# The last step in an order of its own, one square moved, and three more units transposed by DMA

**Trace summary.** The page is one execution under the profiler, slowest core; times in us unless marked ns, Lnnn a source line. Parts: engine busy times, 40 slices in busy tenths (PEclk is TensorE's granted clock), DMA queues, the critical chain, the costliest instruction groups (busy, mean ns, idle before and its releaser), DMA issues.

```text
span 662.6 us, 14294 instructions; the slowest of 8 cores (660.0 to 662.6 us)
## 1 busy us (share of the span) xinstructions
PE 603.0 (91%) x4861; PEld 420.7 (63%) x4861; DVE 432.2 (65%) x769; ACT 402.0 (61%) x762; POOL 130.1 (20%) x162
## 2 busy tenths in 40 slices
PE   0169789979999999999999999999999999999994
PEld 0158466556767767676767776767676767676741
DVE  0285255856858585858597767677777777767664
ACT  2125666565758475757677676767676767666640
POOL 6034010403131111111122413020202020202010
PEclk9999889989999999999999999999999999999997
DMA  8999997583939475423236989432223232210001
GB/s 147 207 198 171 206 193 147 130 176 83 182 86 175 92 133 96 128 64 96 65 96 114 187 152 171 112 96 64 96 65 96 65 96 65 66 49 33 33 33 63
DMA packets 41219, 75.01 MB, mean 113 GB/s; under 512 B 26292, under 2 KB 26420, under 8 KB 39228
## 3 DMA queue, kind: packets, MB, share of 16 engines
q0 software_dynamic: 6624, 31.98, 29.9%
q1 hardware_dynamic: 34524, 42.11, 23.0%
HBM read 79.07 MB, written 17.83 MB: 146 GB/s over the span
## 4 chain that ended last, share of the span: by engine, by line
PE 81%; DMA 11%; ACT 3%; DVE 2%; issue 2%; POOL 1%; ACTq 0%; DVEq 0%; POOLq 0%; SPq 0%
PE ps L416 33%; PE ps L496 16%; PE ps L427 9%; DMA sb_WA<-w_q 6%; PE ps L463 6%; PE ps L479 6%; PE ps L385 2%; PE ps L402 2%; DMA sb_Wout<-w_out 2%; DMA sb_xres<-xin 2%; PE ps L440 1%; PE ps L448 1%; PE ps L436 1%; ACT sb_PT L807 1%; PE ps L371 1%
## 5 line engine op out<-in xcount | busy, mean ns | idle before, releaser
L416 PE MATMUL ps<-sb_hT,sb_WA 128*128 128x256 bf16 x1920 | 222.6, 274 | 3.1 <-ACT sb_sg L750 2.0
L416 PEld LDWEIGHTS ps<-sb_hT,sb_WA 128*128 128x128 bf16 x1920 | 187.7, 98 | 28.6 <-issue 3.8
L807 ACT ACTIVATE sb_PT<-ps 128x512 bf16<-128x512 f32 x204 | 114.6, 587 | 16.8 <-PE ps L463 16.4
L1396 POOL COPY sb_Kz<-sb_Kn 64x1536 bf16<-64x1536 bf16 (+1 forms) x40 | 56.0, 1399 | 212.4 <-DVE sb_Kn L1036 209.9
L1408 POOL TENSOR_TENSOR sb_rden<-sb_rden,sb_sg 128x512 f32<-128x512 f32 x34 | 39.3, 1156 | 231.7 <-ACT sb_rden L816 231.7
L496 PE MATMUL ps<-sb_Wout,sb_yTa 128*128 128x512 bf16 x272 | 71.5, 386 | 5.8 <-DVE sb_yTa L1112 4.6
L463 PE MATMUL ps<-sb_Qz,sb_Kz 128*128 128x256 bf16 x408 | 69.7, 274 | 7.1 <-ACT sb_PT L807 7.0
L496 PE MATMUL ps<-sb_Wout,sb_yTm 128*128 128x512 bf16 x272 | 71.0, 384 | 0.0
L427 PE MATMUL ps<-sb_WA,sb_hT 128*128 128x512 bf16 x272 | 65.5, 384 | 0.0
L1124 DVE TENSOR_TENSOR ps<-ps,sb_gate_bc 128x512 f32<-128x512 f32 x68 | 47.2, 693 | 25.4 <-PE ps L496 25.4
L1087 DVE SCALAR_TENSOR_TENSOR sb_Qz<-ps,sb_cols,sb_tq 64x512 bf16<-64x512 f32 x68 | 51.0, 750 | 13.1 <-ACT sb_tq L799 12.0
(11 more groups left out here) (114 smaller groups left out, 736.7 us busy)
## 6 DMA issues: line engine op xcount, KB each, us to landing
x<-sb_xres SPq DMA_DIRECT2D x18, 512.0 KB, 4.6
sb_xres<-x SPq DMA_DIRECT2D x17, 512.0 KB, 5.5
out<-sb_xres SPq DMA_DIRECT2D x16, 512.0 KB, 2.7
sb_WB<-ada POOLq DMA_DIRECT2D x12, 512.0 KB, 11.3
sb_xres<-xin SPq DMA_DIRECT2D x12, 512.0 KB, 5.7
sb_Wout<-w_out POOLq DMA_DIRECT2D x4, 1024.0 KB, 38.6
sb_xres<-xin POOLq DMA_DIRECT2D x6, 512.0 KB, 58.7
sb_Wout<-ada POOLq DMA_DIRECT2D x4, 512.0 KB, 24.8
```

What stands on the lines that cost most here:

```text
L416: m = nc.tensor.matmul(pj[:, jj * 256:(jj + 1) * 256], lhsT=W[:, kc, c0:c0 + 128], rhs=H[:, kc, :], start=(kc == 0), stop=(kc == 7))
L807: nc.scalar.activation(out=PT[kv * 3 + r][:], in_=ps[3 + t % 2][:], func=AF.Exp).then_inc(s_pt, 1)
L1396: nc.gpsimd.tensor_copy(out=Kz[kv][half, :, c:c + n.w], in_=bass.AP(tensor=v.tensor, offset=v.offset, ap=[list(v.ap[0]), [0, 6], list(v.ap ...
```

**Starting point.**

| what | value |
|---|---|
| time, median of 3 runs | 668.36 us (666.93 to 668.42) |
| the profiled execution: time, span of its slowest core | 663.65 us, 662.6 us |
| busy TensorE matmul, weight load | 603.0 us (91%), 420.7 us (63%) |
| busy VectorE, ScalarE, GpSimd | 432.2 us (65%), 402.0 us (61%), 130.1 us (20%) |
| TensorE share of the chain that ended last | 81% (DMA 11%, ScalarE 3%, VectorE 2%) |

**Task.**

```python
for l in range(2):
    shift, scale, gate = split(silu(c) @ w_ada[l] + b_ada[l])
    h = rms(x) * norm_gain[l] * (1 + scale) + shift
    q, k, v, g_attn, u, v_gm, g_gm = split(h @ w_in[l])
    attn = windowed_gqa(rms(q), rms(k), v, sink[l])      # 128-query blocks, +-128 keys, ALiBi
    gm = u * (w_s[l] @ rms(v_gm) + b_s[l])               # 128-token chunks
    y = concat(attn * silu(g_attn), gm * silu(g_gm))
    x = x + gate * (y @ w_out[l])
```

**Patch.** The DMA also transposes units 4, 10 and 12. In step 2 (the third) the square, scale and norm of unit 5's x move from the front of the step behind the first block's exponentials. Step 16 gets functions of its own on TensorE, ScalarE and VectorE: the first block's output follows both weighings of the second block, and the last outputs of the kernel are in the same function.

```diff
@@ -220,7 +220,7 @@
-    by_dma = [n.u for n in units if 5 <= n.u <= 9 or n.u >= 13]
+    by_dma = [n.u for n in units if 4 <= n.u <= 10 or n.u >= 12]
@@ -618,15 +618,53 @@
             vgm(a, 1, bD)
             score(a, 1, 1, 1)
             score(a, 1, 1, 2)
-            turn(turns[-1], 0, bC)
             project(b, "q", 1, bA, s_q, s_qn)
             out(a, 0, 0, bB)
             weigh(a, 1, 0)
             q_norm(b, 1, bC)
             weigh(a, 1, 1)
             out(a, 0, 1, bD)
-            turn(turns[-1], 1, bC)
             gmlp(a, 1, bB)
+
+        def last(g):
+
+            prev, a, b = at_step(g)
+            kvs = kv_at(g)
+            score(a, 0, 0, 0)
+            project(a, "gg", 0, bC, s_gg, s_sgg)
+            score(a, 0, 0, 1)
+            project(a, "ga", 0, bA, s_ga, s_sg)
+            project(a, "ga", 1, bB, s_ga, s_sg)
+            project(a, "gg", 1, bD, s_gg, s_sgg)
+            score(a, 0, 0, 2)
+            vgm(a, 0, bC)
+            score(a, 0, 1, 0)
+            out(prev, 1, 0, bA)
+            score(a, 0, 1, 1)
+            weigh(a, 0, 0)
+            k_proj(kvs[0], bB)
+            score(a, 0, 1, 2)
+            project(a, "u", 0, bD, s_u, s_ug)
+            k_norm(kvs[0], bB)
+            weigh(a, 0, 1)
+            score(a, 1, 0, 0)
+            score(a, 1, 0, 1)
+            v_proj(kvs[0], bA)
+            project(a, "u", 1, bD, s_u, s_ug)
+            score(a, 1, 0, 2)
+            gmlp(a, 0, bB)
+            vgm(a, 1, bA)
+            score(a, 1, 1, 0)
+            out(prev, 1, 1, bC)
+            score(a, 1, 1, 1)
+            score(a, 1, 1, 2)
+            weigh(a, 1, 0)
+            weigh(a, 1, 1)
+            out(a, 0, 0, bD)
+            out(a, 0, 1, bB)
+            gmlp(a, 1, bC)
+            out(a, 1, 0, bA)
+            out(a, 1, 1, bD)
 
         def eighth(g):
 
@@ -666,14 +704,12 @@
             score(a, 1, 0, 2)
             project(b, "q", 1, bA, s_q, s_qn)
             score(a, 1, 1, 0)
-            turn(turns[-1], 0, bD)
             score(a, 1, 1, 1)
             weigh(a, 1, 0)
             out(a, 0, 0, bB)
             score(a, 1, 1, 2)
             q_norm(b, 1, bD)
             out(a, 0, 1, bC)
-            turn(turns[-1], 1, bD)
             gmlp(a, 1, bB)
             weigh(a, 1, 1)
 
@@ -708,10 +744,9 @@
         for g in range(2, 8):
             step(g)
         eighth(8)
-        for g in range(9, NPAIR):
+        for g in range(9, NPAIR - 1):
             step(g)
-        out(pairs[-1], 1, 0, bA)
-        out(pairs[-1], 1, 1, bD)
+        last(NPAIR - 1)
 
     def scalar_program():
         ac = Queue(nc.scalar)
@@ -818,12 +853,12 @@
         def step(g):
             prev, a, b = at_step(g)
             kvs, norms = kv_at(g), norm_at(g)
-            if norms and g != 7:
+            if norms and g not in (2, 7):
                 square(norms[0])
             prob(a, 0, 0, 0)
             prob(a, 0, 0, 1)
             invert(prev, 1)
-            if norms and g != 7:
+            if norms and g not in (2, 7):
                 scale(norms[0])
             gate_attn(a, 0, bA)
             gate_attn(a, 1, bB)
@@ -837,7 +872,7 @@
             v_scale(a, 0)
             prob(a, 0, 1, 1)
             prob(a, 0, 1, 2)
-            if g == 7:
+            if g in (2, 7):
                 square(norms[0])
                 scale(norms[0])
             if b:
@@ -919,6 +954,35 @@
             v_scale(a, 1)
             prob(a, 1, 1, 2)
             q_scale(b, 1, bC)
+
+        def last(g):
+            prev, a, b = at_step(g)
+            kvs = kv_at(g)
+            prob(a, 0, 0, 0)
+            prob(a, 0, 0, 1)
+            invert(prev, 1)
+            gate_gmlp(a, 0, bC)
+            gate_attn(a, 0, bA)
+            gate_attn(a, 1, bB)
+            gate_gmlp(a, 1, bD)
+            prob(a, 0, 0, 2)
+            prob(a, 0, 1, 0)
+            v_square(a, 0, bC)
+            k_square(kvs[0], bB)
+            prob(a, 0, 1, 1)
+            prob(a, 0, 1, 2)
+            k_scale(kvs[0], bB)
+            prob(a, 1, 0, 0)
+            v_scale(a, 0)
+            prob(a, 1, 0, 1)
+            invert(a, 0)
+            prob(a, 1, 0, 2)
+            v_square(a, 1, bA)
+            prob(a, 1, 1, 0)
+            prob(a, 1, 1, 1)
+            prob(a, 1, 1, 2)
+            v_scale(a, 1)
+            invert(a, 1)
 
         def eighth(g):
             prev, a, b = at_step(g)
@@ -985,9 +1049,9 @@
         for g in range(2, 8):
             step(g)
         eighth(8)
-        for g in range(9, NPAIR):
+        for g in range(9, NPAIR - 1):
             step(g)
-        invert(pairs[-1], 1)
+        last(NPAIR - 1)
 
     def vector_program():
         ve = Queue(nc.vector)
@@ -1268,6 +1332,33 @@
             mixed(a, 1, bB)
             modulate(turns[-1], 1, bC)
             out(a, 0, 1, bD)
+
+        def last(g):
+            prev, a, b = at_step(g)
+            kvs = kv_at(g)
+            attend(prev, 1)
+            v_reduce(a, 0)
+            out(prev, 1, 0, bA)
+            denominator(a, 0, 0)
+            gated_u(a, 0, bD)
+            denominator(a, 0, 1)
+            k_place(kvs[0], bB)
+            v_place(kvs[0], bA)
+            v_norm(a, 0, bC)
+            gated_u(a, 1, bD)
+            mixed(a, 0, bB)
+            attend(a, 0)
+            v_reduce(a, 1)
+            out(prev, 1, 1, bC)
+            denominator(a, 1, 0)
+            denominator(a, 1, 1)
+            v_norm(a, 1, bA)
+            out(a, 0, 0, bD)
+            attend(a, 1)
+            mixed(a, 1, bC)
+            out(a, 0, 1, bB)
+            out(a, 1, 0, bA)
+            out(a, 1, 1, bD)
 
         def eighth(g):
             prev, a, b = at_step(g)
@@ -1343,11 +1434,9 @@
         for g in range(2, 8):
             step(g)
         eighth(8)
-        for g in range(9, NPAIR):
+        for g in range(9, NPAIR - 1):
             step(g)
-        attend(pairs[-1], 1)
-        out(pairs[-1], 1, 0, bA)
-        out(pairs[-1], 1, 1, bD)
+        last(NPAIR - 1)
 
     def gpsimd_program():
         po = Queue(nc.gpsimd)
```

**Estimate beforehand.** TensorE was taken to bound the kernel from about 170 to 631 us, with hardly a gap. Gains 2.7 + 2.5 + 6.4 = 11.6 us, less 1.1 for new waits: 668.36 - 10.5 gives 657.9 us, range 653.0 to 664.0.

**Outcome.** The kernel now needs 1.2% more time.

The changed kernel takes 675.78 us (median of 6 runs, 672.79 to 677.89), the kernel before 667.69 us beside it: a ratio of 1.0116, 95% interval [1.0085, 1.0148]. It is slower, by about 8 us. The ratios here leave disturbed runs out, while some printed medians hold one, so kernels are compared by ratio.

The account below looks back on a forecast made before the run.

Parts of the forecast that it names:

- The transposes move to SyncE's queue, where one lands in 3.2 us, and this stays hidden.: Units 4, 10 and 12: their transposes go to SyncE's queue, one landing in 3.2 us, expected to stay hidden.
- Squaring unit 5's x late returns 2.5 us.: Start of the third step: ScalarE squaring unit 5's x late should return some 2.5 of 3.7 us.
- 1.1 us for new waits.: Whole kernel: 1.1 us taken off the 11.6 us sum of gains, for new waits.
- the strongest way to a slower time: SyncE's in-order queue: late turns of units 5, 10, 12 delay stores and reloads; near 24 us later, 693 us; slower 0.04.
- The last step gives 6.4 us.: Kernel end: first block's output covers most of TensorE's wait, about 3.5 us; clock keeps most of 2.9 us; together 6.4 us.
- Three units lose 2.7 us of TensorE work.: Units 4, 10 and 12 on TensorE: two half transposes each disappear, 0.45 us per half, 2.7 us in all.

**Why the prediction was wrong.**

The forecast was a kernel faster by 10 us, at 657.9 us. It came out slower by 8 us, mainly because of one step of the argument: the DMA transpose of unit 12 did not stay hidden and cost 11.4 us.

- **"The transposes move to SyncE's queue, where one lands in 3.2 us, and this stays hidden."** This failed, and it is the main cause of the outcome. For unit 12 the transpose can go out only after the last product that reads its hT slot, late in step 8. There it meets the loads of the second layer's weights, and its two pieces landed 3.1 to 14.4 us after issue, differently on each core. VectorE waited in its modulation with the freeing of TensorE's bank behind it, and TensorE stood still for 2.5 us on the core that it hit least and 14.0 us on the slowest. Step 8 grew from 37.4 us to 39.8 to 52.9 us, and the slowest core sets the time. With unit 12 alone back on TensorE the kernel took 661.72 us, by the ratio 0.49% less than the kernel before beside it (664.61 us). With unit 12 by DMA and the late square undone instead it was 0.35% slower than before, and with both undone 1.37% faster: the difference, 1.72%, is the 11.4 us (some 3 us either way). With two of the weight loads left out its transposes landed in 3.1 to 3.4 us and step 8 was 38.7 us, so the crowd, far more than the late issue, makes the loss. Even so step 8 was 1.3 us longer than before: the 0.9 us counted for unit 12 did not come there either. The median over 23 transposes, none of them at that place, said nothing of it.
- **"Squaring unit 5's x late returns 2.5 us."** It returned 4.8 us in step 2 and lost 9.6 us in step 3. The turn of unit 5 now held SyncE when pair 1's store was ready; the store went out about 5 us late, met weight loads, and the reload for step 3's first square came late with it. The net loss is 5.8 us: with unit 12 on TensorE the kernel took 0.9951 of the time before with the late square, and 0.9863 without it. With the store issued ahead of that turn, and unit 12 on TensorE, steps 2 and 3 became 3.6 us shorter. The reloads still went out behind the turn and among the weight loads, and took 12.0 and 15.1 us on one core; which of the two makes the rest stays open.
- **"1.1 us for new waits."** This term was to hold both points above; by the ratios of the runs with one or both undone they cost 17.2 us together. The chain of effects had been named as the strongest way to a slower time (late turns hold stores and reloads in SyncE's queue), and it was at work in step 3. In step 8 it was the turn itself that landed late; the chain there does not pass through what stood behind it in SyncE's queue.
- **"The last step gives 6.4 us."** Right in mechanism and size: 44.7 to 38.4 us in the median, 6.3 us. The 16 closing matmuls took 3.63 us instead of 6.40 us, and the idle time before them was 1.49 us instead of 5.2 us. Their granted clock was 1.00 instead of 0.57.
- **"Three units lose 2.7 us of TensorE work."** About right for unit 10: step 7 fell by 1.4 us, where 0.9 us was counted. Step 1, with unit 4, fell by only 0.2 us; why, no run shows. Unit 12's 0.9 us was lost in the wait.

With unit 12 on TensorE and the square at the front, the kernel took 657.30 us beside 664.61 us, a ratio of 0.9863. What is left of the change then, units 4 and 10 and the last step, had been counted at 1.8 + 6.4 = 8.2 us and gave 9.1 us by the ratio: these gains were as real as forecast, and unit 12's turn and the late square ate them.

**What to carry to other kernels.**

A transfer's median landing time holds for the places where it was measured. Before work moves from a busy engine to a DMA queue, look at when its buffer comes free, which loads run in that stretch, and what the engine that waits for it holds up; here one such wait, 2.5 us on one core and 14.0 us on another, cost more than all the rest gained, since the slowest core sets the time. When an instruction is moved later, ask what it holds back in every in-order list that waits for it: here a store and a reload, one step on.

**What the runs showed of the hardware.**

The DMA transpose is sensitive to other traffic beyond what was expected: the same two transposes, issued at the same point of the program, landed 3.1 to 3.4 us after issue with two weight loads left out, and 3.1 to 14.4 us with them. Their issue on SyncE became longer too, from 1.2 to 1.3 us up to 2.75 us. The spread over cores came with that: step 8 was 37.4 us on all eight cores before, and between 39.8 and 52.9 us after.

TensorE's granted clock fell in a gap of 5.40 us on core 0: from 387.9 to 391.0 us it was 0.54, nearly all at the lower of its two levels (half speed), and the four matmuls that came next took 1.86 us. With the two weight loads left out the gap at the same place was 1.46 us, the clock behind it stayed at 1.00, and the same four matmuls took 1.02 us.
